# A transformer layer on eight cores: nine load slots for the first stage, more slots for good behind it, and plain float32 memory projections

## Chip, cores and metric

One Trainium2 chip, all eight of its cores, one launch. Each core computes 64 of the 512 positions by itself; nothing is exchanged between cores. The metric is the device time of the slowest core in microseconds (us), as the median of several runs; lower is better.

## What is computed

Everything is float32. The reference, cut to what matters here:

```python
h = rmsnorm(x, norm_mix)
q_a, f_a, i_a, g_a, q_b, k_b, v_b, gate_a, gate_b = split(h @ w_in)   # w_in 2048 x 9728
o_a = hgrn2_mixer(q_a, f_a, i_a, g_a, lb, hg_norm)      # gated recurrence over all earlier positions
o_b = swa_mixer(q_b, k_b, v_b, positions, sw_sinks)     # sliding window of 128 positions
merged = sigmoid(gate_a) * (o_a @ w_proj_a) + sigmoid(gate_b) * (o_b @ w_proj_b)
x = x + merged @ w_out
x = x + cross_attn(rmsnorm(x, norm_x), rmsnorm(mem, norm_mem), wq_x, wk_x, wv_x, wo_x)  # 256 memory rows
hf = rmsnorm(x, norm_ffn)
x = x + (silu(hf @ w_gate) * (hf @ w_up)) @ w_down       # 2048 -> 5632 -> 2048
return rmsnorm(x, norm_final)
```

## The kernel before

Every weight matrix is cut into **blocks** of 512 columns, a block into **tiles** of four groups of 128 rows (128 partitions x 8 KB, 1 MB), and a tile into two **pieces** of two row groups. A list that Python makes ahead of time, `_order`, is the order of all pieces; `TILES` (256 of them) and `PIECES` (512, numbered from 0) follow from it. SyncE loads the tiles in that order into 8 KB slots of on-chip memory; TensorE multiplies the pieces in that order and counts `piece_done` up by one behind each. A slot is named by its place in KB. `PLACE_FREE[n]` is the last piece that must be done before tile n may go into its slot; SyncE waits for exactly that (L503) and then issues the load (L512). So TensorE's progress through the pieces paces the loads.

The blocks are of two kinds.

- **Window blocks** `f` and `i` (two each) need all 512 positions in front of the core's own (four row tiles of x), because the recurrence is rebuilt in every core. They, `kv` (last row tile alone) and the memory blocks `mk`, `mv` (two row tiles of `mem`) are *split*: weight and operand are each written as a high and a low part in the faster float32r form (ScalarE makes the high part in L814, VectorE the low part in L1042), and TensorE adds three products, high*high, high*low and low*high (L618). A piece of `f` or `i` is 24 such matmuls, one of `kv` 6, one of `mk` or `mv` 12. The high parts sit in a ring of three buffers, `HI_KB`.
- **Own blocks** (all others) need the core's 64 positions alone. They are multiplied in plain float32 with 64 columns of weights loaded; even and odd row groups go to the lower and the upper half of a bank and run at the same time (L606). An own piece is two matmuls, of which the trace shows two records each.

The stages, in the order of the pieces:

1. **Window stage**, pieces 0 to 151: 32 pieces of `f` and `i`, and among them, by an even share, 120 others (`kv`, `qb`, `qa`, `ga`, `gA`, `gB`). The first eight are `f` alone. Recurrence, rotary embedding and sliding-window attention run on ScalarE and VectorE beside it, with small matmuls in between (`decay`, `level`, `state` and so on); `plan()` sets by a table behind which piece each engine does which step. Seven slots (`ALWAYS_KB`, 64 to 104 and 136) serve this stage.
2. **Own stage**, pieces 152 to about 250: `pb` (with the second `state` and the recurrence's output, `scan_out`, in it), `pa`, `wo` with the `mk` pieces strewn in, half of `mv`, `xq`, the other half of `mv`, `xo`. Places 144, 152, 112, 120, 160 and 168 become slots once `state` and `scan_out` are done, 32 to 56 are slots for a few tiles only, since the split memory operand `mem_op` (32 KB) takes them.
3. **Feed-forward stage**: 11 times `fg` and `fu`, then 4 blocks `dn`; 19 slots by then.

GpSimd issues the small constant loads, `x_own` (the core's rows of x) and the eight parts of `mem`.

```python
SPLIT_BLOCKS = ("f", "i", "kv", "mk", "mv")
HI_KB = (128, 132, 180)
BETWEEN_KB = (32, 40, 48, 56)
ALWAYS_KB = tuple(range(64, 112, SLOT)) + (136,)
```

## Time and profile before

| | |
|---|---|
| time, median of 3 runs | 916.26 us (914.98 to 916.72) |
| the profiled execution's own time | 918.62 us |
| its span on the slowest core (core 1) | 917.1 us; the eight cores 909.3 to 917.1 us |
| TensorE busy | 780.4 us (85%), 3488 matmul records |
| VectorE, ScalarE, GpSimd busy | 257.4 us (28%), 203.0 us (22%), 11.5 us (1%) |
| bytes moved | 278.69 MB, 277.48 MB of them read, mean 304 GB/s over the span |

The span runs from the first to the last instruction of a core. The own time of the profiled execution is 1.5 us longer than the span, and 2.4 us longer than the median of the other runs. A busy TensorE is not one at its peak: the granted clock is shown apart, as a share of 2.4 GHz.

### The profile page before, as it was taken

Reading aid. Unit: us, or ns where it says so; the run is one execution under the profiler, and the core shown is the slowest. Engines: PE = TensorE matmul, PEld = TensorE weight load, DVE = VectorE, ACT = ScalarE, POOL = GpSimd, SP = SyncE. Lnnn points to the kernel's source line nnn. Section 1 sums busy time; section 2 is a strip of 40 time slices with the busy share of each in tenths; the row PEclk is TensorE's granted clock in tenths of the full one; section 3 lists DMA queues with packets and bytes.
Section 4 is the critical chain, followed back from the end, with each engine's and each line's share of the span. In section 5 each row is a group of like instructions: output and inputs, shape, how many; then the busy total and the mean of one; then the engine's idle time right before and its main releaser. Section 6 shows DMA issues by size and latency. Waiting matters only on the chain.

```text
span 917.1 us, 10488 instructions; the slowest of 8 cores (909.3 to 917.1 us)
## 1 busy us (share of the span) xinstructions
PE 780.4 (85%) x3488; PEld 398.6 (43%) x3488; DVE 257.4 (28%) x399; ACT 203.0 (22%) x305; POOL 11.5 (1%) x25
## 2 busy tenths in 40 slices
PE   4988999999999999899999999997676675866653
PEld 3866555555666666335456743332222221211110
DVE  3857111624444420564232231211111110000001
ACT  3764111612142113352132221110000000000001
POOL 2000000000000000000000000000000000000000
PEclk9999999999999999788888779999999998899997
DMA  9954889998798998999999999999999999999993
GB/s 263 348 198 132 262 259 309 292 286 259 251 306 248 289 332 278 316 344 344 342 330 338 329 301 343 342 346 323 343 344 345 331 341 328 339 342 338 334 335 122
DMA packets 39553, 278.69 MB, mean 304 GB/s; under 512 B 4624, under 2 KB 4656, under 8 KB 6480
## 3 DMA queue, kind: packets, MB, share of 16 engines
q1 hardware_dynamic: 38176, 273.17, 90.5%
q0 software_dynamic: 1328, 4.86, 2.1%
q8 instruction: 32, 0.52, 0.2%
q14 instruction: 17, 0.14, 0.0%
HBM read 277.48 MB, written 0.52 MB: 303 GB/s over the span
## 4 chain that ended last, share of the span: by engine, by line
PE 60%; DMA 20%; SPq 14%; ACT 2%; issue 2%; DVE 1%; DVEq 0%; ACTq 0%; POOLq 0%
PE psum L618 26%; PE psum L606 26%; SPq L512 14%; DMA raw<-in_w_down 11%; DMA raw<-in_w_up 4%; DMA raw<-in_w_gate 4%; PE psum L751 2%; PE psum L654 1%; PE psum L664 1%; DMA gains<-in_gains 1%; PE psum L687 1%; ACT keys L852 0%; PE psum L789 0%; ACT high L814 0%; PE psum L736 0%
## 5 line engine op out<-in xcount | busy, mean ns | idle before, releaser
L606 PE MATMUL psum<-raw,hx 128*64 128x512 f32 x736 | 175.3, 611 | 46.5 <-DMA raw<-in_w_up 27.3
L618 PE MATMUL psum<-high,hl 128*128 128x512 f32 x544 | 136.4, 402 | 18.7 <-ACT high L814 18.7
L606 PE MATMUL psum<-raw,act_op 128*64 128x512 f32 x352 | 87.6, 618 | 49.8 <-DMA raw<-in_w_down 49.8
L618 PEld LDWEIGHTS psum<-high,hl 128*128 128x128 f32 x544 | 102.1, 192 | 55.2 <-issue 34.2
L952 ACT ACTIVATE part<-psum 64x512 f32<-64x512 f32 x57 | 33.8, 592 | 402.7 <-PE psum L606 395.9
L606 PEld LDWEIGHTS psum<-raw,hx 128*64 128x64 f32 x736 | 51.9, 138 | 157.4 <-issue 156.3
L606 PE MATMUL psum<-raw,own_op 128*64 128x512 f32 x448 | 104.8, 599 | 0.0
L1042 DVE TENSOR_TENSOR low<-raw,high 128x1024 fp32r<-128x1024 f32 x56 | 67.9, 1222 | 56.9 <-ACT high L814 55.6
L606 PEld LDWEIGHTS psum<-raw,act_op 128*64 128x64 f32 x352 | 25.6, 139 | 110.2 <-issue 110.1
L814 ACT ACTIVATE high<-raw 128x1024 fp32r<-128x1024 f32 x56 | 58.1, 1050 | 63.5 <-DMA raw<-in_w_in 43.0
L618 PE MATMUL psum<-low,hl 128*128 128x512 f32 x272 | 68.4, 390 | 2.2 <-DVE low L1042 2.2
L618 PEld LDWEIGHTS psum<-low,hl 128*128 128x128 f32 x272 | 50.8, 188 | 13.7 <-issue 3.4
L606 PEld LDWEIGHTS psum<-raw,own_op 128*64 128x64 f32 x448 | 30.9, 136 | 52.2 <-issue 50.9
L1316 DVE TENSOR_TENSOR part<-psum,part 64x512 f32<-64x512 f32 x12 | 8.2, 681 | 147.4 <-ACT part L952 147.4
L618 PE MATMUL psum<-high,mem_op 128*128 128x512 f32 x128 | 37.7, 444 | 0.0
L606 PE MATMUL psum<-raw,m_op 128*64 128x512 f32 x128 | 37.0, 710 | 0.0
L1341 DVE TENSOR_TENSOR ff_u<-psum,part 64x512 f32<-64x512 f32 x11 | 7.5, 682 | 101.2 <-ACT part L952 101.2
L618 PEld LDWEIGHTS psum<-high,mem_op 128*128 128x128 f32 x128 | 26.8, 218 | 15.0 <-issue 10.4
L606 PE MATMUL psum<-raw,ob 128*64 128x512 f32 x64 | 18.6, 719 | 3.8 <-DVE part L1309 3.8
L618 PE MATMUL psum<-low,mem_op 128*128 128x512 f32 x64 | 19.5, 433 | 0.0
L1294 DVE COPY act_op<-psum 128x256 f32<-128x256 f32 x11 | 4.7, 425 | 52.6 <-PE psum L751 52.6
L1337 DVE TENSOR_TENSOR ff_g<-psum,part 64x512 f32<-64x512 f32 x11 | 7.5, 683 | 36.4 <-ACT part L952 36.4
(218 smaller groups left out, 539.1 us busy)
## 6 DMA issues: line engine op xcount, KB each, us to landing
raw<-in_w_in SPq DMA_DIRECT2D x76, 1024.0 KB, 9.0
raw<-in_w_gate SPq DMA_DIRECT2D x44, 1024.0 KB, 32.4
raw<-in_w_up SPq DMA_DIRECT2D x44, 1024.0 KB, 31.7
raw<-in_w_down SPq DMA_DIRECT2D x44, 1024.0 KB, 34.1
raw<-in_w_out SPq DMA_DIRECT2D x16, 1024.0 KB, 16.0
raw<-in_w_proj_b SPq DMA_DIRECT2D x8, 1024.0 KB, 16.0
raw<-in_w_proj_a SPq DMA_DIRECT2D x8, 1024.0 KB, 11.6
x_raw<-in_x_win SPq DMA_DIRECT2D x8, 512.0 KB, 22.1
```

The lines of the kernel that those rows point to most:

```text
L512: sp.dma_start(raw[n][:, 0:m * N], w[:, k0 * N:(k0 + m) * N]).then_inc(sem, 16)
L606: last = pe.matmul(bank[BANK[b]][rows, :], own_operand(b, k), raw[n][:, f], start=k < 2, stop=k >= rows_of(b) - 2)
L618: last = pe.matmul(bank[o], stat_op, w, start=p == FIRST[b] and half == 0 and k == 0 and i == 0, stop=p == END[b] and half == 1 and k == k ...
L654: last = pe.matmul(bank[6 + t % 2], lhs, o[rows, j, :], start=j == t and x == 0, stop=j == LAST and x == 1)
L664: last = pe.matmul(bank[6 + c][:, h * DV:(h + 1) * DV], keys[rows, t, c * N + h * P:c * N + (h + 1) * P], vals[c][rows, t, h * DV:(h + 1) ...
L687: last = pe.matmul(bank[6 + n % 2][upper, f], l[:, f], r[:, f], start=True, stop=True)
L751: last = pe.matmul(bank[6 + i % 2][:, k * OWN:(k + 1) * OWN], src[rows, first + k * P:first + (k + 1) * P], twice[rows, :], start=True, st ...
L814: act.activation(high[HI_PLACE[i]][:, 0:m * N], raw[n][:, col:col + m * N], ACT.Copy).then_inc(hi_ready, 1)
L952: act.activation(part[to, :], bank[BANK[b]][other, :], ACT.Copy).then_inc(part_ready, 1)
L1042: dve.tensor_tensor(low[n][:, f], raw[n][:, f], high[HI_PLACE[SPLIT[q]]][:, 0:m * N].bitcast(F32), ALU.subtract).then_inc(lo_ready, 1)
L1316: dve.tensor_tensor(t, s, t, ALU.add).then_inc(sum_kept, 1)
L1337: dve.tensor_tensor(ff_g[to, :], s, t, ALU.add).then_inc(sum_kept, 1)
```

## The change

- **Order of the pieces.** Behind the first eight `f` pieces come eight of `qb` and then two of `f` with `kv` among them, once more the same, and then groups of 2 window pieces and 10 or 11 own ones. `pb` is mixed in with the own pieces of this stage instead of following it. Behind the window stage (whose last `i` piece is now 156) and the rest of `pb` stand all of `mk` and half of `mv`, then `pa`, `wo`, `xq`, the rest of `mv`, `xo`. `wo` and `mk` are no longer mixed.
- **Slots.** The constants move from 204 to 180, which makes 204 and 212 slots from the start: nine instead of seven. The high parts have two buffers instead of three. Places 32 to 56 are slots for good once the window's operand there is used up, 128 once the window stage ends, 24 for one tile. In the feed-forward stage 21 slots are in use.
- **Memory projections.** `mem` is loaded at once into `mem_op` (16 KB, in ScalarE's queue, four parts), VectorE multiplies it by its gains in place (8 times), and TensorE multiplies it with the raw weights in plain float32 and 128 columns of weights loaded (L564 of the new kernel): no high and low parts for `mk`, `mv` and `mem`, 4 matmuls in a piece instead of 12.
- **Queues.** GpSimd issues nothing any more. ScalarE's queue issues `gains` (first of all), `mem`, `x_own` and the final gains; SyncE issues the other constants behind tiles 3 and 7.
- **Small moves.** The operand parts of x are made three parts ahead (`H_AHEAD`), the recurrence's output goes to banks 6 and 7 instead of 0 and 1, and some steps stand a piece later.

The diff, cut to its core:

```diff
+    heavy = pieces_of([t for b in (("f", 0), ("f", 1), ("i", 0), ("i", 1)) for t in tiles_of(b)])
+    keys = pieces_of(tiles_of(("kv", 0)))
+    first, second, *light = [pieces_of(tiles_of((name, c))) for name, n in (("qb", 2), ("qa", 2), ("ga", 2), ("gA", 4), ("gB", 4), ("pb", 4)) for c in range(n)]
+    light = [piece for block in light for piece in block]
+    order = heavy[:X_PARTS]
+    for i, own in ((0, first), (2, second)):
+        order += own
+        for j in (i, i + 1):
+            order += heavy[X_PARTS + j:X_PARTS + j + 1] + keys[2 * j:2 * j + 2]
+    rest = heavy[X_PARTS + 4:]
+    groups = len(rest) // 2 + 1
+    for i in range(groups):
+        order += light[i * len(light) // groups:(i + 1) * len(light) // groups] + rest[2 * i:2 * i + 2]
...
-_behind = pieces_of([t for c in range(4) for t in tiles_of(("pb", c))])
-_order = _window + _behind + pieces_of([t for c in range(4) for t in tiles_of(("pa", c))]) + output_phase()
+_values = pieces_of(tiles_of(("mv", 0)))
+_order = _window + pieces_of(tiles_of(("mk", 0))) + _values[:4] + pieces_of([t for name in ("pa", "wo") for c in range(4) for t in tiles_of((name, c))]
+                                                                          + tiles_of(("xq", 0))) + _values[4:]
...
-SPLIT_BLOCKS = ("f", "i", "kv", "mk", "mv")
+SPLIT_BLOCKS = ("f", "i", "kv")
-HI_KB = (128, 132, 180)
+HI_KB = (128, 132)
...
-ALWAYS_KB = tuple(range(64, 112, SLOT)) + (136,)
+WINDOW_KB = (32, 40, 48, 56)
+KEYS_TURNED_KB, HIGH_SLOT_KB, MERGED_KB = 24, 128, 0
+ALWAYS_KB = tuple(range(64, 112, SLOT)) + (136, 204, 212)
...
+H_AHEAD = 3
...
-        C0 = 204
+        C0 = 180
...
+                    if n == KT // CK - 1:
+                        sp.dma_start(ident[:, :], a["ident"]).then_inc(S("ident_in"), 16)
+                        sp.dma_start(twice[:, :], a["twice"]).then_inc(S("ident_in"), 16)
+                        sp.dma_start(stage[:, 0], a["after"]).then_inc(S("after_in"), 16)
+                        sp.dma_start(bound_in[:, :, :], a["hg_lower"]).then_inc(S("bound_in"), 16)
...
+                        if b[0] in ("mk", "mv"):
+                            for k in range(k0, k0 + m):
+                                for t in range(MT):
+                                    last = pe.matmul(bank[(0 if b[0] == "mk" else 2) + t], mem_op[:, k, t * P:(t + 1) * P], raw[n][:, col + (k - k0) * N:col + (k - k0 + 1) * N],
+                                                     start=k == 0, stop=k == KT - 1)
+                            last.then_inc(piece_done, 1)
+                            return
...
+                def mem_load():
+
+                    act.wait_ge(piece_done, window_done(MEM_END_KB) + 1)
+                    for i in range(X_PARTS // 2):
+                        rows = slice(2 * i * PK, 2 * (i + 1) * PK)
+                        act.dma_start(mem_op[:, rows], a["mem"][:, rows]).then_inc(S("mem_in"), 16)
...
+                act.dma_start(gains[:, :], a["gains"]).then_inc(S("gains_in"), 16)
                 for q in SPLIT_BEHIND[-1]:
+                    h_high(q)
                     split_high(q)
+                h_high(H_AHEAD - 1)
```

How far SyncE may have gone follows from the table of slots. With the last `i` piece done (151 before, 156 now) 84 tiles may have been issued before, 92 now, of which the last three wait for that very piece. With piece 251 done it is 145 before and 147 now. Between pieces 163 and 183 the table releases tiles 97 to 101 at once (all behind `scan_out`) and then one tile every two pieces.

What this does to the order of the instructions is shown at three places; each row is one or more matmuls or loads in a row (x4: four of them), `raw_N` is tile N - 44, and a row ends in the shape that is written.

**TensorE, behind the last piece of the first `f` block.** Before, `kv` (rows of 4 and 2 matmuls) follows at once:

```order
L618 MATMUL psum<-high_329,hl 128x512 x16
L618 MATMUL psum<-low_303,hl 128x512 x8
L618 MATMUL psum<-high_330,hl 128x512 x4
L618 MATMUL psum<-low_304,hl 128x512 x2
L618 MATMUL psum<-high_328,hl 128x512 x4
L618 MATMUL psum<-low_304,hl 128x512 x2
L618 MATMUL psum<-high_329,hl 128x512 x4
L618 MATMUL psum<-low_305,hl 128x512 x2
L618 MATMUL psum<-high_330,hl 128x512 x4
L618 MATMUL psum<-low_305,hl 128x512 x2
L618 MATMUL psum<-high_328,hl 128x512 x4
L618 MATMUL psum<-low_306,hl 128x512 x2
```

In the changed kernel four tiles of `qb` come first (a row each), and `kv` stands in twos behind an `f` piece:

```order
L583 MATMUL psum<-high_321,hl 128x512 x16
L583 MATMUL psum<-low_303,hl 128x512 x8
L571 MATMUL psum<-raw_48,own_op 64x512 x4
L571 MATMUL psum<-raw_49,own_op 64x512 x4
L571 MATMUL psum<-raw_50,own_op 64x512 x4
L571 MATMUL psum<-raw_51,own_op 64x512 x4
L583 MATMUL psum<-high_320,hl 128x512 x16
L583 MATMUL psum<-low_304,hl 128x512 x8
L583 MATMUL psum<-high_321,hl 128x512 x4
L583 MATMUL psum<-low_305,hl 128x512 x2
L583 MATMUL psum<-high_320,hl 128x512 x4
L583 MATMUL psum<-low_305,hl 128x512 x2
```

Sixteen own matmuls (8 pieces) now stand between the last piece of `f` block 0, on whose results ScalarE works, and the next piece that needs a high and a low part.

**TensorE, end of the window stage.** Before, from the first `state` step on; `ob` marks `pb` pieces, `vals,keys` are the two `state` steps:

```order
L664 MATMUL psum<-vals_336,keys 128x128 x16
L606 MATMUL psum<-raw_119,own_op 64x512 x2
L618 MATMUL psum<-high_328,hl 128x512 x16
L618 MATMUL psum<-low_319,hl 128x512 x8
L606 MATMUL psum<-raw_120,ob 64x512 x4
L664 MATMUL psum<-vals_337,keys 128x128 x16
L606 MATMUL psum<-raw_121,ob 64x512 x4
L606 MATMUL psum<-raw_122,ob 64x512 x2
```

In the changed kernel:

```order
L571 MATMUL psum<-raw_119,ob 64x512 x4
L571 MATMUL psum<-raw_120,ob 64x512 x4
L571 MATMUL psum<-raw_121,ob 64x512 x2
L629 MATMUL psum<-vals_327,keys 128x128 x16
L583 MATMUL psum<-high_320,hl 128x512 x16
L583 MATMUL psum<-low_319,hl 128x512 x8
L583 MATMUL psum<-high_321,hl 128x512 x16
L583 MATMUL psum<-low_319,hl 128x512 x8
L571 MATMUL psum<-raw_121,ob 64x512 x2
L571 MATMUL psum<-raw_123,ob 64x512 x4
L571 MATMUL psum<-raw_124,ob 64x512 x2
L629 MATMUL psum<-vals_328,keys 128x128 x16
```

Five pieces of `pb` now stand ahead of the last `i` pieces, which stand together.

**TensorE, behind the recurrence's output.** Before (`o_nat` marks the two turns of the gated output):

```order
L606 MATMUL psum<-raw_122,ob 64x512 x2
L606 MATMUL psum<-raw_123,ob 64x512 x4
L606 MATMUL psum<-raw_124,ob 64x512 x4
L606 MATMUL psum<-raw_125,ob 64x512 x4
L606 MATMUL psum<-raw_126,ob 64x512 x2
L751 MATMUL psum<-twice,o_nat 128x64 x4
L606 MATMUL psum<-raw_126,ob 64x512 x2
L751 MATMUL psum<-twice,o_nat 128x64 x4
L606 MATMUL psum<-raw_127,ob 64x512 x4
L606 MATMUL psum<-raw_128,oa 64x512 x4
```

In the changed kernel (`mem_op` rows are `mk` and `mv` pieces):

```order
L571 MATMUL psum<-raw_125,ob 64x512 x2
L571 MATMUL psum<-raw_126,ob 64x512 x4
L571 MATMUL psum<-raw_127,ob 64x512 x4
L564 MATMUL psum<-raw_128,mem_op 128x512 x4
L600 MATMUL psum<-ones,mem_sum 128x1 x2
L564 MATMUL psum<-raw_128,mem_op 128x512 x4
L564 MATMUL psum<-raw_129,mem_op 128x512 x4
L714 MATMUL psum<-twice,o_nat 128x64 x4
L564 MATMUL psum<-raw_129,mem_op 128x512 x4
L714 MATMUL psum<-twice,o_nat 128x64 x4
L564 MATMUL psum<-raw_130,mem_op 128x512 x8
L564 MATMUL psum<-raw_131,mem_op 128x512 x8
```

The turns of the gated output stand three and four pieces behind the last `pb` piece instead of among them, with plain float32 memory pieces around them, and `pa` begins only behind 12 memory pieces.

## Rows read from the trace of the kernel before

**Rows 1.** The page's 40 slices of 22.9 us: TensorE, granted clock, DMA share, GB/s.

```profile
PE   4988999999999999899999999997676675866653
...
PEclk9999999999999999788888779999999998899997
DMA  9954889998798998999999999999999999999993
GB/s 263 348 198 132 262 259 309 292 286 259 251 306 248 289 332 278 316 344 344 342 330 338 329 301 343 342 346 323 343 344 345 331 341 328 339 342 338 334 335 122
```

**Rows 2.** Windows, core 1: stretch, length, busy PE, PEld, DVE, ACT, POOL, clock, DMA share, GB/s.

```profile
0.00:353.00 353.00, 331.84 (x1590) 212.71 (x1592) 141.93 (x211) 113.98 (x148) 10.97 (x24) 1.00 0.87 270
353.00:380.00 27.00, 22.29 (x114) 10.66 (x116) 8.15 (x13) 13.02 (x20) 0.00 (x0) 0.97 0.88 276
380.00:548.00 168.00, 165.48 (x660) 89.83 (x656) 59.88 (x95) 46.42 (x87) 0.00 (x0) 0.78 0.99 333
353.00:548.00 195.00, 187.77 (x772) 100.49 (x772) 68.03 (x108) 59.44 (x106) 0.00 (x0) 0.81 0.97 325
548.00:903.00 355.00, 258.90 (x1121) 84.81 (x1120) 43.28 (x70) 26.62 (x45) 0.53 (x1) 0.98 0.99 336
```

**Rows 3.** The chain that ended last, core 1: start us, us, what.

```profile
1.56 8.20 DMA gains<-in_gains
...
13.69 39.70 PE psum L618 x168
...
171.69 4.44 PE psum L606 x20
176.13 5.67 PE psum L618 x24
...
347.27 5.70 PE psum L618 x24
...
414.13 3.37 PE psum L618 x12
...
482.48 2.14 PE psum L758 x16
...
548.09 16.52 PE psum L606 x68
...
868.92 34.09 DMA raw<-in_w_down
903.14 1.95 PE psum L606 x8
```

**Rows 4.** SyncE's queue in order of time: start us, us to the last issue.

```profile
319.05 28.64 SPq L512 DMA_DIRECT2D raw<-in_w_proj_b  x8
...
546.95 8.01 SPq L512 DMA_DIRECT2D raw<-in_w_up  x4
```

**Rows 5.** Windows, core 1, around the drop of the clock.

```profile
380.00:392.00 12.00, 12.00 (x38) 5.34 (x36) 6.23 (x13) 3.53 (x8) 0.00 (x0) 0.50 1.01 341
392.00:396.00 4.00, 4.00 (x22) 1.40 (x20) 2.80 (x7) 2.07 (x6) 0.00 (x0) 1.00 1.02 342
398.00:523.00 125.00, 124.27 (x499) 70.39 (x496) 42.74 (x63) 34.11 (x59) 0.00 (x0) 0.81 0.99 340
533.00:556.00 23.00, 23.00 (x102) 9.65 (x100) 8.32 (x18) 7.37 (x16) 0.00 (x0) 0.81 0.95 308
560.00:600.00 40.00, 40.00 (x196) 14.83 (x194) 9.83 (x15) 5.05 (x9) 0.00 (x0) 1.00 1.00 343
```

**Rows 6.** Windows, core 6, the same stage.

```profile
398.00:504.00 106.00, 104.72 (x498) 60.99 (x496) 41.96 (x61) 34.10 (x59) 0.00 (x0) 1.00 0.99 341
512.00:556.00 44.00, 43.94 (x222) 17.63 (x220) 13.91 (x27) 9.96 (x20) 0.00 (x0) 1.00 1.00 341
```

**Rows 7.** Spans and mean granted clocks of cores 1 and 6.

```profile
core 1: 917.1 us, clock 0.945
...
core 6: 909.3 us, clock 0.974
```

**Rows 8.** Waits of TensorE, 353 to 380 us.

```profile
PE psum L606 <- DVE part L1309: 3.8, 1, 3.8
```

**Rows 9.** Issue to landing of the parts of x.

```profile
DMA to landing us min/median/max: 3.9/22.1/29.7
```

**Rows 10.** Issue to landing of the weight tiles (L512).

```profile
DMA to landing us min/median/max: 4.8/16.0/40.1
```

**Rows 11.** Timeline, 23 to 34 us: third piece of `f`, and the first use of `bound_in`.

```profile
23.04 1.06 ACT L814 ACTIVATE high<-raw 128x1024 fp32r<-128x1024 f32 x1 [3.16 <-DMA raw<-in_w_in]
...
26.03 3.79 PE L618 MATMUL psum<-high,hl 128*128 128x512 f32 x16
...
33.17 1.23 DVE L1104 TENSOR_TENSOR bound_in<-bound_in 128x1024 f32<-128x1024 f32 x1 [0.17 <-DVE x_raw L1092]
```

**Rows 12.** Waits of TensorE, 0 to 76 us: total, times, longest.

```profile
PE psum L618 <- ACT high L814: 17.5, 3, 13.7
PE psum L618 <- DVE low L1042: 2.2, 3, 1.9
```

**Rows 13.** The page's groups: own pieces of `hx`, busy us, mean ns.

```profile
L606 PE MATMUL psum<-raw,hx 128*64 128x512 f32 x736 | 175.3, 611 | 46.5 <-DMA raw<-in_w_up 27.3
```

More of the change, by code:

```diff
@@ L77, in window_phase @@
 def window_phase():
-    window = pieces_of([t for b in (("f", 0), ("f", 1), ("i", 0), ("i", 1)) for t in tiles_of(b)])
-    light = pieces_of([t for name, n in (("kv", 1), ("qb", 2), ("qa", 2), ("ga", 2), ("gA", 4), ("gB", 4)) for c in range(n)
-                       for t in tiles_of((name, c))])
-    order = []
-    used = 0
-    for i, piece in enumerate(window):
-        share = max(0, i + 1 - X_PARTS) * len(light) // (len(window) - X_PARTS)
-        order += light[used:share]
-        used = share
-        order.append(piece)
@@ L90, in window_phase @@
-    return order
-def output_phase():
-    keys, values = [pieces_of(tiles_of((name, 0))) for name in ("mk", "mv")]
-    output = pieces_of([t for c in range(4) for t in tiles_of(("wo", c))])
-    share = len(output) // len(keys)
-    order = []
-    for i, key in enumerate(keys):
-        own = output[i * share:(i + 1) * share]
-        order += own[:-1] + [key] + own[-1:]
-    half = len(values) // 2
-    return order + values[:half] + pieces_of(tiles_of(("xq", 0))) + values[half:]
+    heavy = pieces_of([t for b in (("f", 0), ("f", 1), ("i", 0), ("i", 1)) for t in tiles_of(b)])
@@ L193 @@
     PLACE.append(_kb)
-BETWEEN_USED = max([LAST_PIECE[n] for n in range(BETWEEN_TILL) if PLACE[n] in BETWEEN_KB], default=0)
 KEYS_PLACE_FROM = min(n for n, kb in enumerate(PLACE) if kb in KEYS_KB)
@@ L287, in plan @@
     at(behind(e, 64 + 3 * NL), ("state", 0), pe=-1)
+    m = window_done(MEM_END_KB) + 2
+    at(m, ("mem_load",))
+    for i in range(X_PARTS):
+        at(m + 8 + i, ("mem_squares", i))
     x = END["i", 1]
     at(x, ("values", 1))
-    at(x + 3, ("state", 1), pe=-1)
-    at(x + 5, ("scan_out",))
-    at(x + 6, ("scan_square",))
-    at(x + 7, ("mean", "o"), act=1)
-    at(x + 9, ("root", "o"), ("scan_gate",))
+    at(x + 4, ("state", 1))
+    at(x + 6, ("scan_out",))
+    at(x + 7, ("scan_square",))
+    at(x + 8, ("mean", "o"), act=1)
+    at(x + 10, ("root", "o"), ("scan_gate",))
+    at(FIRST["mk", 0], ("mean", "mem"), ("root", "mem"))
     for c in range(2):
-        at(x + 14 + c, ("turn", "oa", c), pe=-1)
+        at(FIRST["mk", 0] + 2 + c, ("turn", "oa", c))
     for b in OWN_BLOCKS:
@@ L310, in plan @@
                 at(END[name, c] + EVAC + 4, ("turn", kind, c), pe=1)
-    w = x + MEM_SPLIT_FROM
-    for k in range(KT):
-        at(w + k, ("mem_split", k))
-    w = w + KT + 4
-    for i in range(X_PARTS):
-        at(w + i, ("mem_squares", i))
-    w += X_PARTS
-    at(w + 3, ("mean", "mem"), pe=-1, act=1)
-    at(w + 5, ("root", "mem"))
     at(END["wo", 3] + EVAC + 4, ("mean", "x1"), act=1)
@@ L557, in operand_wait @@
                     elif name in ("mk", "mv"):
[L558 removed]
+                        pe.wait_ge(S("mem_scaled"), (k + m) // PK)
                     elif name == "xo":
```

170 lines of the change are left out of this document (78 added, 92 removed).

## The prediction

> **What bounds the kernel now.** I read the 40 slices first [rows 1]. The last line shows the shape: until about 380 us the DMA engines move 132 to 348 GB/s, and from then to the last slice 301 to 346. The line of TensorE shows the other side: full until about 600 us, two thirds full behind. So the kernel has three parts. Until 353 us TensorE has all the work and the loads wait for slots, from about 600 us on TensorE waits for loads, and between them both look busy.
>
> The windows put numbers on this [rows 2]: 270 GB/s up to 353 us (the last `i` piece, whose 5.70 us begin at 347.27 [rows 3]), 333 in 380 to 548, 336 in 548 to 903. At 903.1 us the last load has landed, and 917.1 - 903.1 = 14.0 us of tail follow [rows 3].
>
> Which of the two sets the pace of the middle? SyncE's queue tells. TensorE starts piece 252 at 548.09 us [rows 3], and the load that piece 251 releases (tile 144, the first of the last four `fu` tiles in the row) is issued at 546.95 [rows 4]: the queue has no slot in hand and is waiting for TensorE. So on core 1 the end is the start of piece 252, call it T, plus 355 us in which the rest comes at 336 GB/s, plus 14 us: T + 369. Core 6 shows the other case. Its clock is 1.00 where core 1 has 0.81 [rows 5, 6], and although 150 us at a clock higher by 0.19 are worth 28 us of TensorE's time, it ends only 7.8 us earlier [rows 7], with its loads at 341 GB/s: there the DMA engines are the bound.
>
> The clock matters, then. TensorE works at full clock until it idles 3.8 us for a bank [rows 8], is at 0.50 in 380 to 392 (its level of 1.2 GHz), at 1.00 (2.4 GHz) for some 4 us, and at 0.81 from about 397 to 556 [rows 5]. From 353 to 548 it is busy 187.77 us at a mean of 0.81 [rows 2], which is 152 us of work at full clock.
>
> **The change, part by part.** Prices at full clock: an own piece is a fifth of 4.44 us, 0.89; an `f` or `i` piece 5.67; a split memory piece 12/24 of that, 2.83 (3.37 at 0.81) [rows 3].
>
> *Start.* ScalarE and VectorE wait for `gains`, which take 8.20 us and land at 9.76 [rows 3]. From ScalarE's queue they should land as other small or early loads do, 3.9 us or more [rows 9], so that the first weight tile (issue about 1.5, 4.8 us [rows 10]) is then last, at 6.3. That would be 3.5 us. But the third piece's high part waits until 23.04 for its tile, and the piece starts at 26.03 [rows 11]; with 1.06 us for the high part only 1.9 us are to be had. I take 2; the bounds are 0 and 3.5. `bound_in` now lies in SyncE's queue behind tile 3, some 9.5 MB deep, about 30 us at 336 GB/s; it is first used at 33.17 [rows 11], so it costs nothing, with little to spare.
>
> *kv.* Between 60 and 76 us TensorE waits 17.5 + 2.2 - 13.7 = 6.0 us for high and low parts [rows 12], because eight short pieces follow on each other while ScalarE also does the sigmoids. Eight `qb` pieces (7.1 us) now cover those. With two high buffers a `kv` piece still waits for the one two places ahead: about 1.1 us for ScalarE and 1.2 for VectorE against 1.4 us of TensorE. I take 3.5 us of gain; bounds 0 and 6.
>
> *pb.* Five of its pieces move ahead of the last `i` piece: 5 x 0.89 = 4.4 us more. The last `i` piece then ends at 353.0 + 4.4 - 2 - 3.5 = 352 us. In pairs the `i` pieces have their high parts made during ten own pieces (8.9 us), so two buffers cost nothing there.
>
> *Slots.* At 352 us 92 tiles may be issued, three of them just then, and about half a tile is on its way: 88.5 landed against 83.5 before. Check: 83.5 x 1.049 MB + 7.7 MB of other inputs is 95.3 MB, and 353 us x 270 GB/s is 95.3 [rows 2]. Five tiles at 3.12 us (1.049 MB at 336 GB/s) are 15.6 us of loading, if the loads are the bound. The dip to 276 GB/s in 353 to 380 [rows 2] should go too, as three tiles are released at 352 and five behind `scan_out`.
>
> *Memory projections.* The nearest row of plain float32 with 128 columns of weights is the turn of the keys: 16 records of 128 columns in 2.14 us at 0.81 [rows 3], 0.109 us each at full clock, so 0.435 for 512 columns and 8 x 0.435 = 3.48 us a piece. Against 2.83 that is 0.65 x 16 = +10.4 us. Bounds: 8 records at the own pieces' pace of 0.222 would be 1.78 a piece (-17 us), records of 0.611 us, the mean of an own record [rows 13], one behind the other, 4.9 (+33). I take the row of the same form. VectorE and ScalarE lose the splits of 16 pieces and of `mem` and gain 8 short steps; nobody waits for them there, so that counts nothing.
>
> *The wait at the scan.* The 3.8 us for a bank [rows 8] came because VectorE stood in the chain of the gated output while `pb` needed its sum. Now `mk` pieces follow, which use other banks, and `pa` comes about 45 us later. The idle time goes, and with it, I expect, the stretch at 0.50, which cost 6.3 us of 12.6. No new wait takes its place: `mk` needs banks 0 and 1 (values copied during four `pb` pieces) and `mem_scaled` (made 20 pieces earlier).
>
> *Sum for TensorE.* From 352 us to T it has 152 - 4.4 + 10.4 = 158 us of work at full clock. I let the 0.81 begin at 397 us as before: 45 us of work are done by then, the other 113 take 113/0.8125 = 139, and the gap in the cross attention costs about 5 more (2.7 idle, 2.3 for its low clock): T = 397 + 139 + 5 = 541. The same sum on the kernel before gives 548. With two more slots, 6.2 us of loads are already done at T: the end is 541 + 369 - 6.2 = 904 us of span, 13 less. The profiled execution's own time is 1.5 us over its span and 2.4 over the median, so that is **903 us** against 916.26.
>
> **The rivals.**
> *Full clock (B).* If the low clock came from the idle gap, then without the gap 0.81 may come late or not at all. T = 352 + 158 + 5 = 515, and then the loads bound: 88.5 tiles + 7.2 MB = 100.0 MB landed at 352, 177.5 MB left, 204 us at 341 GB/s [rows 6] and 321 at 336 make 525, with the tail a span of 891, a time of 890. For it: the window stage ran 353 us at 1.00 [rows 2], and 560 to 600 too [rows 5]. Against it: core 1 was at 1.00 and dense when 0.81 began, 5 us behind the return of the clock.
> *The low level from the last window piece on (C).* 158/0.8125 + 5 = 199.5, T = 551.5, span 914, time 913. The gains ahead of it are then nearly eaten by float32 projections in a slow clock. For it: dense work, saturated loads and no pause from 352 on.
> The Trainium skill, "TensorE: Matmul & The Clock Gate", "Part 1: The HAM clock gate", says that a die with three cores in dense matmuls is held at 13/16 of the clock as long as the load lasts. Of the own stage the trace agrees with the level (0.81), of the window stage it does not (1.00); by that rule alone C or the next case would come.
> *Slower than before (D).* The same level reaches into the window stage, where every piece is on the path. Each microsecond of work there then takes 1.23. From C there are 2.8 us to the old 917.1, so it decides once the level begins 12 us of work ahead of the last `i` piece, about 340 us; from 200 us on, the last `i` piece ends at 387, T is 586.5 and the span 949. For it: loads and TensorE are closer together there than before, with 284 GB/s wanted instead of 270. Against it: in the 15th slice the loads ran at 332 GB/s beside a full TensorE, and its clock has the page's highest digit, 9 [rows 1].
>
> **How the numbers follow.** The forecast (A) 0.50, B 0.27, C 0.13, D 0.10. A's own range is 897 to 912: onset of 0.81 between 352 and 420 us, start and `kv` at their bounds. The range of 888 to 915 takes in B and C and leaves out D and the bad end of the float32 price. About 0.2% (1.8 us) is what can be told from no change: A, B and half of C are faster, 0.84; same 0.06; slower 0.10.
>
> **What would show it.** The last `i` piece ends at about 352 us, with 284 GB/s up to there (100.0 MB; before 270). No wait of TensorE for a bank or part between there and the cross attention. A float32 memory piece takes about 3.5 us at full clock. The queue issues the load behind piece 251 just as TensorE gets there (A, C), or TensorE waits for loads before it (B). Wrong I would be if the window stage ended behind 358 us (two high buffers too few, or late constants), if a memory piece cost 4.9 us, or if the loads stood still during them because the ring of slots is full, which in A they do for some tiles.

## The result: slower, 943.5 us against 916.3

The changed kernel took 943.5 us (median of 5 runs, 937.9 to 977.6) where the kernel before takes 916.26 (914.98 to 917.45). In some runs, the one of 977.6 us among them, the cores of one die have a lower mean clock than those of the other; the ratio without such runs is 1.022 with an interval of 1.015 to 1.030, and run again on another chip the changed kernel had 1.023 (1.021 to 1.025). The forecast was 903 with a range of 888 to 915: wrong in sign, by 40 us.

The execution that was profiled has a span of 936.3 us on its slowest core and an own time of 937.9. The spans and clocks of its cores:

```profile
core 0: 936.3 us, clock 0.946
core 1: 931.0 us, clock 0.943
core 2: 920.4 us, clock 0.967
core 3: 920.2 us, clock 0.967
core 4: 917.4 us, clock 0.970
core 5: 921.0 us, clock 0.969
core 6: 919.2 us, clock 0.969
core 7: 914.2 us, clock 0.969
```

Two things show already. Cores 0 and 1 are at 0.945 and the slowest; but the other six, at the clock that core 6 had before (0.97 [rows 7]), take 914 to 921 us and not less than before [rows 7]. So there are two losses: one at equal clock, and one by the clock. Before, the low clock was there as well: three of the four pairs of neighbouring cores (0 to 5) had a mean of 0.940 to 0.945 in the profiled execution, and yet ended at 914.7 to 917.1 us. What is new is what the low clock costs.

The 40 slices of the changed kernel (core 0, 23.4 us each; TensorE, granted clock, DMA share, GB/s) answer to [rows 1]:

```profile
PE   5799999999999978999999999976666665866663
...
PEclk9999999999998875888999999999999999799998
DMA  8978789988787991797499999999999999999993
GB/s 270 327 250 266 262 274 314 314 266 286 237 279 234 304 344 70 251 342 292 138 339 348 346 331 339 345 346 329 343 346 346 324 346 333 345 336 343 344 326 128
```

The GB/s go up and down as in [rows 1] at first, but slice 16 (351 to 374 us) stands at 70 and slice 20 (445 to 468 us) at 138. The clock falls from the 13th slice on, not from the 17th.

### The profile page after: what moved, and what is told of

Same layout as the page of the kernel before. It is cut to its first block, busy times and chain, and to the rows that moved or that the text cites. A ratio compares the mean times of both kernels' runs of the same rounds, so it can differ in the third digit from the quotient of the medians.

```text
span 936.3 us, 10212 instructions; the slowest of 8 cores (914.2 to 936.3 us)
## 1 busy us (share of the span) xinstructions
PE 788.3 (84%) x3424; PEld 392.0 (42%) x3424; DVE 237.0 (25%) x376; ACT 181.4 (19%) x273; POOL 0.2 (0%) x4
## 4 chain that ended last, share of the span: by engine, by line
PE 53%; DMA 24%; SPq 16%; ACT 3%; issue 2%; DVE 2%; ACTq 0%; DVEq 0%
PE psum L571 21%; PE psum L583 17%; SPq L481 15%; DMA raw<-in_w_down 12%; DMA raw<-in_w_gate 7%; PE psum L564 7%; DMA mem_op<-in_mem 3%; DMA bound_in<-in_hg_lower 2%; PE psum L714 2%; PE psum L629 2%; PE psum L619 1%; ACT high L775 1%; SPq L464 1%; DVE low L1016 1%; PE psum L652 1%
## 5 line engine op out<-in xcount | busy, mean ns | idle before, releaser
L583 PE MATMUL psum<-high,hl 128*128 128x512 f32 x544 | 139.2, 408 | 13.9 <-ACT high L775 13.0
L583 PEld LDWEIGHTS psum<-high,hl 128*128 128x128 f32 x544 | 105.4, 197 | 45.8 <-issue 24.3
L583 PE MATMUL psum<-low,hl 128*128 128x512 f32 x272 | 71.6, 404 | 6.1 <-DVE low L1016 6.1
L564 PE MATMUL psum<-raw,mem_op 128*128 128x512 f32 x128 | 64.7, 665 | 0.0
L583 PEld LDWEIGHTS psum<-low,hl 128*128 128x128 f32 x272 | 53.3, 197 | 18.3 <-issue 7.3
L1016 DVE TENSOR_TENSOR low<-raw,high 128x1024 fp32r<-128x1024 f32 x40 | 48.4, 1224 | 37.7 <-ACT high L775 36.3
L775 ACT ACTIVATE high<-raw 128x1024 fp32r<-128x1024 f32 x40 | 41.3, 1050 | 35.2 <-PE psum L583 25.7
L1298 DVE TENSOR_TENSOR part<-psum,part 64x512 f32<-64x512 f32 x12 | 8.2, 682 | 138.8 <-ACT part L929 138.7
L564 PEld LDWEIGHTS psum<-raw,mem_op 128*128 128x128 f32 x128 | 26.2, 210 | 33.8 <-issue 33.6
L571 PE MATMUL psum<-raw,m_op 128*64 128x512 f32 x128 | 28.7, 596 | 0.0
L1291 DVE TENSOR_TENSOR part<-psum,part 64x512 f32<-64x512 f32 x8 | 5.5, 689 | 78.9 <-ACT part L929 78.7
## 6 DMA issues: line engine op xcount, KB each, us to landing
raw<-in_w_out SPq DMA_DIRECT2D x16, 1024.0 KB, 14.2
```

The source lines that it names most:

```text
L564: last = pe.matmul(bank[(0 if b[0] == "mk" else 2) + t], mem_op[:, k, t * P:(t + 1) * P], raw[n][:, col + (k - k0) * N:col + (k - k0 + 1) ...
L571: last = pe.matmul(bank[BANK[b]][rows, :], own_operand(b, k), raw[n][:, f], start=k < 2, stop=k >= rows_of(b) - 2)
L583: last = pe.matmul(bank[o], stat_op, w, start=p == FIRST[b] and half == 0 and k == 0 and i == 0, stop=p == END[b] and half == 1 and k == k ...
L775: act.activation(high[HI_PLACE[i]][:, 0:m * N], raw[n][:, col:col + m * N], ACT.Copy).then_inc(hi_ready, 1)
L1016: dve.tensor_tensor(low[n][:, f], raw[n][:, f], high[HI_PLACE[SPLIT[q]]][:, 0:m * N].bitcast(F32), ALU.subtract).then_inc(lo_ready, 1)
```

## Where the time went

**At full clock: a wait in ScalarE's queue.** Windows of core 2 (columns as in [rows 2]); its last `i` piece ends at 377 us, its last `xo` piece at 535:

```profile
0.00:377.00 377.00, 343.57 (x1608) 223.62 (x1608) 154.12 (x231) 123.27 (x160) 0.20 (x4) 0.96 0.83 269
340.00:360.00 20.00, 14.70 (x77) 8.88 (x73) 15.38 (x24) 9.62 (x11) 0.00 (x0) 0.76 0.73 260
360.00:377.00 17.00, 17.00 (x65) 13.79 (x64) 0.00 (x0) 0.60 (x1) 0.00 (x0) 0.77 0.20 60
377.00:535.00 158.00, 155.28 (x650) 70.49 (x648) 32.60 (x60) 25.85 (x55) 0.00 (x0) 0.99 0.97 323
535.00:920.40 385.40, 271.77 (x1172) 90.14 (x1168) 50.37 (x86) 32.31 (x58) 0.00 (x0) 0.97 0.97 327
```

Before, the stage ended at 353 us with 270 GB/s [rows 2]; the forecast was 352 with 284. Here TensorE is busy 343.57 of 377 us and its clock drops to 0.76. The waits of core 2 between 280 and 385 us (total, times, longest) say for what:

```profile
ACT mem_squared L943 <- DMA mem_op<-in_mem: 21.5, 1, 21.5
DVE mem_total L1078 <- ACT mem_squared L943: 19.9, 1, 19.9
...
PE psum L652 <- DVE level_z L1213: 9.5, 1, 9.5
...
PE psum L571 <- DVE gates L1287: 4.2, 1, 4.2
```

`mem` is issued by ScalarE at 307.5 us (core 0), beside the weight tiles of up to nine slots, and its last part lands over 20 us later. ScalarE's step that squares it (L943) is only eight pieces behind the issue, and everything behind that step on ScalarE waits as well, in order. The timeline of ScalarE on core 2, where nothing stands between 325 and 333.53 us:

```profile
333.53 0.63 ACT L943 ACTIVATE mem_squared<-mem_op 128x512 f32<-128x512 f32 x1 [21.49 <-DMA mem_op<-in_mem]
334.78 0.63 ACT L943 ACTIVATE mem_squared<-mem_op 128x512 f32<-128x512 f32 x1 [0.62 <-DVE mem_total L1078]
335.31 0.61 ACT L877 ACTIVATE level_z<-level_z 128x512 f32<-128x512 f32 x1
```

The third row is the exponential of `level_z` that TensorE needs through VectorE (L1213): 9.5 us of idle TensorE, 4.2 more for `gates`, and the lower clock (0.76 in 340 to 377 us) behind the idle time. TensorE is late, so SyncE's queue finds the slots taken. Its waits on core 2 between 280 and 470 us:

```profile
SPq L472 <- PE psum L583: 51.2, 5, 22.4
SPq L472 <- PE psum L564: 41.9, 6, 8.3
```

**At full clock, smaller: `bound_in`.** From the chain of waits of core 0 (start us, us, what):

```profile
14.72 21.52 DMA bound_in<-in_hg_lower
37.47 1.23 DVE low L1016
38.84 19.81 PE psum L583 x80
```

It lands at 36.24 us and is first used on VectorE ahead of a low part (L1016). Waits of VectorE and TensorE on core 0, 0 to 80 us (total, times, longest):

```profile
DVE bound_in L1086 <- DMA bound_in<-in_hg_lower: 8.0, 1, 8.0
...
PE psum L583 <- DVE low L1016: 5.8, 1, 5.8
```

The forecast said "it costs nothing, with little to spare". It came 3 us behind the first use of before (33.17 [rows 11]), and VectorE was ready for it 8.0 us earlier, at 28.4 us. The clock fell too (mean 0.96 in 20 to 60 us, where before it was 1.00).

**By the clock.** Windows of core 0 of the changed kernel around its stretch at 0.81:

```profile
280.00:290.00 10.00, 10.00 (x59) 5.01 (x58) 3.99 (x4) 4.37 (x5) 0.00 (x0) 1.00 0.99 308
290.00:295.00 5.00, 5.00 (x20) 3.98 (x19) 3.77 (x10) 2.49 (x4) 0.00 (x0) 0.81 1.02 334
295.00:440.00 145.00, 136.04 (x542) 79.99 (x541) 39.31 (x69) 24.90 (x36) 0.00 (x0) 0.77 0.77 261
...
452.00:500.00 48.00, 48.00 (x224) 19.41 (x224) 10.75 (x18) 5.95 (x12) 0.00 (x0) 1.00 0.85 281
```

TensorE was full and at 1.00 before it, and it came at about 290 us; before, the same level began at about 397 us [rows 5]. Where the time is lost, the first and last start (us) of the window's low parts and of the `xo` pieces show, cores 0 and 2:

```profile
L583 PE MATMUL psum<-low,hl x272: 387/389/767, 16.6 to 379.4; 128*128 128x512 f32 x136
L571 PE MATMUL psum<-raw,ox x32: 592/592/1112, 540.1 to 549.8; 128*64 128x512 f32 x32
...
L583 PE MATMUL psum<-low,hl x272: 387/389/763, 17.2 to 377.0; 128*128 128x512 f32 x136
L571 PE MATMUL psum<-raw,ox x32: 592/592/1115, 525.5 to 535.0; 128*64 128x512 f32 x32
```

At the end of the window stage core 0 is only 2.4 us behind core 2 (and core 1, at 376.7, not at all), though its clock has been low since 290 us: core 2 stands idle for `mem` meanwhile. At the end of `xo` it is 14.8 us behind, at the end of the span 15.9. So in this execution the low clock costs time behind the last `i` piece. In executions without the wait for `mem`, or with the level from 236 us on, it costs time ahead of it (below).

## The experiments

Fourteen experiments ran, on four chips: e1 to e4 on one, e5 to e8 on a second, e9 to e12 on a third, e13 and e14 on a fourth. The kernel before ran beside each group, with medians of 922.79, 922.15, 922.13 and 922.41 us. The clock comes and goes in **pairs of cores** (0 and 1, 2 and 3, ...), and a run's time is that of its slowest pair, so the table takes pairs apart: a pair counts as full when its mean clock is 0.962 or more, as low when it is below; a die with a core below 0.925 is left out. Each entry is the number of pairs and the median of their spans (the slower core of a pair). On full pairs the kernel before has 919.2 to 919.6 us on all four chips, so full pairs can be compared across them. `W` is the start of the last matmul of the last `i` piece on full cores of the profiled execution.

| kernel | time, all runs | full pairs | low pairs | W |
|---|---|---|---|---|
| before, four chips | 922 | 196: 919.4 | 8: 920 to 946 | |
| changed (e7) | 943.85 | 13: 925.9 | 9: 941.2 | 369 to 379 |
| e1 squares later | 940.41 | 7: 903.5 | 13: 929.7 | 352, 353 |
| e2 `bound_in` first | 941.21 | 8: 922.2 | 8: 939.3 | 369, 375 |
| e3 both | 931.92 | 5: 899.4 | 11: 924.7 | all low |
| e4 both, strewn | 921.17 | 18: 899.8 | 28: 917.1 | 348 to 352 |
| e5 seven slots | 926.75 | 21: 908.4 | 15: 925.0 | 352 to 362 |
| e6 old window | 922.58 | 20: 913.1 | 2: 928.3 | 357 to 359 |
| e8 before, gains first | 923.32 | 44: 919.7 | 2: 922.7 | 352 to 356 |
| e9 `kv` together | 934.85 | 20: 913.6 | 4: 936.1 | 363 to 366 |
| e10 one by one | 917.38 | 20: 902.0 | 4: 927.7 | 351 to 353 |
| e11 old window, strewn | 914.55 | 23: 912.0 | 1: 931.6 | 357 to 359 |
| e12 one by one, strewn | 920.69 | 21: 897.4 | 5: 919.1 | 351 to 354 |
| e13 `kv` together, one by one, strewn | 909.51 | 19: 907.0 | 1: 931.3 | 361 to 364 |
| e14 is e12 again | 921.94 | 24: 897.5 | 4: 920.4 | 351 to 353 |

### The wait for `mem` and `bound_in`: e1, e2, e3, e7

```diff
# e1, on the changed kernel
-        at(m + 8 + i, ("mem_squares", i))
+        at(m + 20 + i, ("mem_squares", i))
# e2, on the changed kernel
-                        sp.dma_start(bound_in[:, :, :], a["hg_lower"]).then_inc(S("bound_in"), 16)
...
                 act.dma_start(gains[:, :], a["gains"]).then_inc(S("gains_in"), 16)
+                act.dma_start(bound_in[:, :, :], a["hg_lower"]).then_inc(S("bound_in"), 16)
# e3: both; e7: the changed kernel, unedited
```

> The changed kernel with one edit: ScalarE's and VectorE's eight steps on mem stand 12 pieces later, so that ScalarE's queue does not stand still while mem is on its way (19.6 to 21.5 us in the changed kernel). Theory 1 (the wait in ScalarE's queue holds up the level chain and the last i pieces): TensorE's waits of 4.6 to 9.5 us for the level chain and 4.2 us for VectorE go, the last i piece ends at about 355 us instead of 374 to 380, a time some 20 us shorter, about 920. Theory 2 (it is the block of twelve float32 memory pieces, during which the slots run full and the loads stand still): the last i piece may end earlier, but the loads then stand still as much longer later, time within 5 us of the changed kernel's 938 to 943.

> The changed kernel with one edit: bound_in is loaded by ScalarE's queue right behind gains, not by SyncE behind the fourth weight tile. Theory 1 adds: VectorE stood 8.0 us for bound_in in its queue, and TensorE 5.8 us behind that at 33 us, with a low clock after it. So f block 0 ends near 58 us instead of 65.2, and what comes later moves by 5 to 7 us; the wait for mem stays: 931 to 937. Theory 2: no change of the time, since the loads and slots of the later stage bound it.

> Both edits. Theory 1: the sum, 25 to 28 us less than the changed kernel, 910 to 915, below the kernel before; the last i piece ends near 350 us. Theory 2: 930 or more.

> The changed kernel itself, unedited, on the same chip as the others. Both theories of the wait: cores at full clock end at 917 to 923 (the wait for mem in ScalarE's queue costs them about 20 us against e3_both's 899), cores with 0.81 in the window stage at 934 to 944. If the 0.81 comes by the chip rather than by the kernel, its share of low pairs follows that of the other kernels of this job; if by the kernel, it is high (over 1 in 3) here too while the kernel before has it in under 1 of 10.

At full clock the two are plain, and they add: 925.9 (e7), 903.5 (e1, 22.4 less), 922.2 (e2, 3.7 less), 899.4 (e3, 26.5 less). e7 ran on another chip than e1 to e3; on their own chip the step from e2 to e3 is 22.8 us and that from e1 to e3 4.1. The windows of core 6 of e1, whose clock is at 1.00 from 220 to 500 us, answer to those of core 2 above:

```profile
0.00:353.20 353.20, 333.09 (x1608) 216.60 (x1608) 148.99 (x222) 120.79 (x156) 0.20 (x4) 0.99 0.88 281
353.20:512.30 159.10, 156.52 (x650) 71.36 (x648) 38.08 (x69) 28.27 (x59) 0.00 (x0) 0.98 1.00 334
512.30:902.30 390.00, 271.00 (x1172) 89.61 (x1168) 50.41 (x86) 32.31 (x58) 0.00 (x0) 0.97 0.97 323
```

TensorE waits for nothing between 280 and 385 us there, its last `i` piece ends at 353.2, and 281 GB/s up to there are 99.2 MB (forecast: 352 us, 284 GB/s, 100.0 MB). The wait behind `bound_in` (5.4 us at the longest) is still in this execution; with both edits, full cores of e4 reach this point at 348 to 352 us. So without the wait for `mem` the window stage ends where the forecast put it, and without both waits the changed kernel is 20 us faster than the kernel before at full clock. But the times over all runs moved little (e1 was expected at about 920 and e3 at 910 to 915, and they took 940.41 and 931.92), since nearly every run had low pairs: 13 of 20 in e1, 8 of 16 in e2, 11 of 16 in e3, 9 of 22 in e7, and 6 of 18 in the first runs of the changed kernel; before had 8 of 204.

### The block of twelve memory pieces: e4

```diff
-_order = _window + pieces_of(tiles_of(("mk", 0))) + _values[:4] + pieces_of([t for name in ("pa", "wo") for c in range(4) for t in tiles_of((name, c))]
-                                                                          + tiles_of(("xq", 0))) + _values[4:]
+_keys = pieces_of(tiles_of(("mk", 0)))
+def strewn(name, own):
+    rest = pieces_of([t for c in range(4) for t in tiles_of((name, c))])
+    share = len(rest) // len(own)
+    return [piece for i, x in enumerate(own) for piece in rest[i * share:(i + 1) * share - 1] + [x] + rest[(i + 1) * share - 1:(i + 1) * share]]
+_order = _window + _keys[:4] + strewn("pa", _values[:4]) + strewn("wo", _keys[4:]) + pieces_of(tiles_of(("xq", 0))) + _values[4:]
```

`x_own_load` moves behind the last of these `mv` pieces; e1's and e2's edits are in it.

> Both edits, and only four memory pieces stand in a block: four values pieces are strewn into pa and four keys pieces into wo. Theory 1: as with both edits, within 3 us. Theory 2: the loads no longer stand still for 12 to 15 us in that block (105 GB/s in 440 to 460 us), so 6 us or more below the version with both edits.

At full clock it gave nothing here (899.8 for 899.4), at the low clock 7.6 us (917.1 for 924.7). A memory piece lasts 3.63 us on core 0 at full clock and frees half a tile, 144 GB/s; twelve in a row hold the slots, which I take for the dip to 138 GB/s in slice 20. It is not free at full clock in every order: from e10 to e12 below the same edit took 4.6 us off the full pairs of one chip (902.0 to 897.4), and core 0 loaded 337 GB/s between the last `i` piece and the last `xo` piece instead of 322. From the chain of waits of core 0 of the changed kernel:

```profile
517.17 3.63 PE psum L564 x8
```

### What brings the low clock into the window stage: e5, e6, e8, e9, e10, e13

In the profiled execution of e3, core 0, the level begins at 236 us and ends at 391, with TensorE full before, during and behind it:

```profile
230.00:235.00 5.00, 5.00 (x39) 2.63 (x40) 1.92 (x2) 2.23 (x4) 0.00 (x0) 1.00 0.93 233
...
240.00:385.00 145.00, 145.00 (x676) 94.35 (x672) 53.80 (x84) 37.62 (x51) 0.00 (x0) 0.81 0.79 250
...
395.00:400.00 5.00, 5.00 (x17) 2.27 (x14) 3.07 (x6) 0.12 (x1) 0.00 (x0) 1.00 1.04 329
```

The onsets seen in profiled executions lie at about 236 us (e1 to e5, e7, on some pairs) or 290 us (the changed kernel, e1, e3); the stretch lasts 155 to 160 us each time. With the level from 236 us on, low pairs end the window stage 20 us later than full ones of the same execution (e4: 371 for 348 to 352); with the level from 290 us on, 12 us later (e1: 364 and 365 for 352 and 353). Was it the two more slots?

```diff
# e5, on e3
-ALWAYS_KB = tuple(range(64, 112, SLOT)) + (136, 204, 212)
+ALWAYS_KB = tuple(range(64, 112, SLOT)) + (136,)
+EXTRA_KB = (204, 212)
...
-        elif _kb == HIGH_SLOT_KB:
+        elif _kb == HIGH_SLOT_KB or _kb in EXTRA_KB:
```

> e3_both with places 204 and 212 as slots only behind the window stage: seven load slots in it as before, everything else as in e3_both. If the two more slots (loads issued earlier, more of them in flight beside TensorE) bring the 0.81 clock into the window stage, pairs of cores with it there become as rare as in the kernel before (4 of 50 pairs in the runs of the last job, against 11 of 16 in e3_both), and the slowest core ends at 900 to 910. If it has nothing to do with the slots, 8 or more pairs in 16 have it, with 922 to 936 us there. Cores at full clock should lose two slots' worth of loads behind the window stage at most 6 us: 899 to 905.

No: 15 of 36 pairs are low, where 8 or more in 16 were expected if the slots have no part in it, and as few as before if they have; the changed kernel itself (e7) had 9 of 22 on the same chip. Two slots cost 9.0 us at full clock (908.4 for 899.4) where 6 at most was expected; on core 3 of e5 TensorE also waits 4.6 us for `gates` late in the window stage. Then the order of the window's pieces:

```diff
# e6, on e3: window_phase() of the kernel before, and
-_order = _window + pieces_of(tiles_of(("mk", 0)))
+_order = _window + pieces_of([t for c in range(4) for t in tiles_of(("pb", c))]) + pieces_of(tiles_of(("mk", 0)))
# e8, on the kernel before: gains first in ScalarE's queue instead of GpSimd's
-                pool.dma_start(gains[:, :], a["gains"]).then_inc(S("gains_in"), 16)
...
             def _(act):
+                act.dma_start(gains[:, :], a["gains"]).then_inc(S("gains_in"), 16)
```

> e3_both with the pieces of the window stage in the order of the kernel before (kv in one block behind the first f block, f and i pieces one by one with five own pieces between, pb behind the last i piece). If the new order (f and i pieces in pairs, no pause at kv) brings the 0.81 clock into the window stage, the low pairs become rare here, under 3 in 16, and the slowest core ends near 905 to 915. If the order has no part in it, 8 or more pairs in 16 are low. At full clock the kv stage should cost its 3.5 to 6 us again and pb 4.4 us less ahead of the last i piece: last i piece at 350 to 355, core at 900 to 906.

> The kernel before with one edit: gains are issued first of all in ScalarE's queue instead of GpSimd's. First matmul 2 us earlier than before (11.4 for 13.7). If the start is all it touches, the last i piece comes 2 us earlier (350 to 351) and the whole 1 to 2 us: ratio 0.998 to 1.000. If the loads bound the end anyway at full clock, nothing: 1.000. The share of pairs with 0.81 in the window stage stays that of the kernel before (under 1 in 10) unless an earlier start alone calls it.

The order is it: 2 of 22 pairs low in e6, where e5 and e7 have 24 of 58 on the same chip. Its time at full clock is 913.1 and not the expected 900 to 906: the stage ends 5 to 7 us later than in e4 and e10, and `pb` still stands behind it. The rest of the 13.7 us over e3 is not taken apart. e8 changed nothing that counts (1.001, interval 1.000 to 1.002), neither time nor clock. e9 and e10 take the order apart:

```diff
# e9, on e3
-    first, second, *light = [pieces_of(tiles_of((name, c))) for name, n in (("qb", 2), ("qa", 2), ("ga", 2), ("gA", 4), ("gB", 4), ("pb", 4)) for c in range(n)]
+    light = [pieces_of(tiles_of((name, c))) for name, n in (("qb", 2), ("qa", 2), ("ga", 2), ("gA", 4), ("gB", 4), ("pb", 4)) for c in range(n)]
...
-    order = heavy[:X_PARTS]
-    for i, own in ((0, first), (2, second)):
...
-    rest = heavy[X_PARTS + 4:]
+    order = heavy[:X_PARTS] + keys
+    rest = heavy[X_PARTS:]
# e10, on e3; light and heavy pieces in smaller shares
-    groups = len(rest) // 2 + 1
+    groups = len(rest) + 2
...
-        order += light[i * len(light) // groups:(i + 1) * len(light) // groups] + rest[2 * i:2 * i + 2]
+        order += light[i * len(light) // groups:(i + 1) * len(light) // groups] + rest[i:i + 1]
```

> e3_both with kv in one block right behind the first f block, as in the kernel before, and the f and i pieces in pairs as in the change. In e3_both 11 of 16 pairs of cores had 0.81 in the window stage, with the old order of the window (e6_old_window) 2 of 22. Theory P (the pause and low clock around kv keep the 0.81 away): low pairs become rare, under 1 in 5. Theory Q (the f and i pieces standing in twos call it): over half stay low, slowest core 925 to 935. At full clock the stage ends 3 to 6 us later than in e3_both (about 900), so near 905.

> e3_both with kv mixed among qb as in the change, but the f and i pieces behind it one by one with five or six own pieces between, and about a dozen pb pieces left behind the last i piece. Theory Q: low pairs become rare, under 1 in 5, and the slowest core is at full clock, 899 to 905. Theory P: over half stay low, 922 to 936. Both could hold in part: then e9_kv_together and this one both lie between.

Each alone has a lower share, 4 of 24 both times, so neither theory holds by itself. (No kernel with both parts of the new order ran on this chip.) `kv` together is the dear one: its waits are back (e9, core 0, 40 to 120 us, TensorE's waits: total, times, longest),

```profile
PE psum L578 <- ACT high L770: 4.7, 2, 3.6
PE psum L578 <- DVE low L1012: 2.3, 3, 1.8
```

where e3 has, on core 2 in 60 to 120 us,

```profile
PE psum L582 <- ACT high L774: 0.6, 1, 0.6
PE psum L582 <- DVE low L1016: 0.3, 2, 0.2
```

and e9 ends at 913.6 at full clock (expected near 905), e10 at 902.0. The last step is to join the parts:

```diff
# e11: e6 with the memory pieces strewn as in e4
# e12, e14: e10 with them strewn
# e13: e12 with e9's edit too (kv in one block, pb still mixed in)
```

> e6_old_window (old order of the window stage; 913 at full clock, low pairs rare) with the twelve memory pieces strewn among pa and wo as in e4_strewn, four left in a block. At full clock the loads bound behind the window, so strewing gave e4_strewn nothing over e3_both (900 and 899): 910 to 913 here. On cores with 0.81 it gave 7 us (917 for 925).

> e10_one_by_one with the memory pieces strewn as in e4_strewn. If theory Q holds this beats both kernels: all cores near 898 to 903, ratio 0.975 to 0.985. If theory P holds it equals e4_strewn: 917 to 920, ratio 0.998.

> e12_one_by_one_strewn with kv in one block behind the first f block. So far the low clock in the window stage came in about half of the pairs of cores where the order had both mixed kv and f/i in twos, in 4 of 24 and 9 of 50 where it had one of them, in 3 of 46 where it had neither. If the two add (theory R), this has it in about 1 of 15 pairs, and at full clock the pause at kv costs 5 us: 902 to 905, ratio 0.980 to 0.985, nearly every run. If kv's place does nothing once f and i stand one by one (theory S), 1 in 6 stay low, and 3 of 6 runs end near 925.

> e12_one_by_one_strewn once more, unedited, for its share of low pairs (5 of 26 before) and its ratio: 897 to 900 where all pairs are at full clock (ratio 0.976), 917 to 922 where one is not (0.998).

e12 and e14 are the fastest where all pairs keep the clock: 899 to 900 us in three runs, ratio 0.975 in e14 (interval 0.973 to 0.977, from its two such runs). But the other twelve runs had a pair at a lower clock, and their medians over all runs, 920.69 and 921.94, are no better than before. e13 costs 9.6 us more at full clock than e12 (907.0, expected 902 to 905) and had one low pair in 20: 909.51 us over all its runs, ratio 0.985 (0.984 to 0.987). It **beats both kernels**, 13 us under the one before. e11 (914.55) does too, by 8.

Counted together: 90 of 174 pairs low with both parts of the new order (first runs, e1 to e5, e7), 17 of 102 with one (e9, e10, e12, e14), 4 of 66 with neither (e6, e11, e13). Three cautions. The pairs of one run are not independent, so the step from 17 of 102 to 4 of 66 may be chance. The four with one part ran on other chips than those with both, so the step from half to a sixth may in part be the chip's; within one chip the order is compared once, e5 and e7 (24 of 58) against e6 (2 of 22) and e8 (2 of 46). And chips differ: on the chip of the first result the kernel before, with neither part, had three low pairs of four in its profiled execution, against 8 of 204 on the others. Low pairs are counted here wherever in the run the level came. On core 0 of e14 it came behind the window stage:

```profile
360.00:370.00 10.00, 10.00 (x56) 5.01 (x57) 1.57 (x3) 2.43 (x4) 0.00 (x0) 1.00 1.01 339
...
380.00:520.00 140.00, 139.22 (x446) 55.33 (x445) 19.88 (x39) 13.18 (x32) 0.00 (x0) 0.81 0.95 317
...
540.00:560.00 20.00, 20.00 (x105) 8.56 (x106) 5.92 (x15) 6.87 (x15) 0.00 (x0) 1.00 0.99 298
```

That core's last `i` piece ended at 352.0 us, yet its span is 918.9 where full ones have 894 to 900. So the new kernels pay for a low pair behind the window stage too: 22.9 us in e14, where e4's low pairs (in its profiled execution ahead of the last `i` piece) cost 17.3. In the kernel before a low pair cost less: core 1 started its last `xo` piece 22.4 us behind core 6 (539.2 against 516.8) and ended 7.8 us behind it, 917.1 against 909.3 [rows 7]. That it has fewer loads in hand, and so waits for them behind that point at either clock, is my reading; no run tests it.

## Right and wrong, by the prediction's own steps

- **Start.** Right: the first matmul is at 11.39 us, 2.3 earlier than before (forecast 2). But it did not reach the end of the window stage, as `bound_in` took it back.
- **`bound_in`.** Wrong: "it costs nothing, with little to spare". The estimate of 30 us in the queue gave an arrival that would do; it came at 36.24 where VectorE was ready at 28.4 us, and cost 3.7 to 4.1 us.
- **kv.** Right that the waits go: of 6.0 us in 60 to 76 us, 0.9 us is left for high and low parts in e3. Their worth (3.5 us, at most 6) was set low: taking `kv` together again cost 14.2 us in e9 against e3 and 9.6 in e13 against e12, and 10 to 13 us show already at the end of the window stage. The clock's drop behind the waits is in it (0.68 in 70 to 80 us on core 0 of e9).
- **The memory operand. This is the step that failed most.** The forecast counted what VectorE and ScalarE do for `mem` as nothing, "nobody waits for them there". It looked at their busy time, and not at the landing that ScalarE waits for with everything of the recurrence behind it in its queue: 22.4 us at full clock, more than the whole gain that was forecast (13).
- **Last `i` piece, bytes, slots.** Wrong in the changed kernel (377 for 352), right to 1 us without the wait for `mem` (353.2, 99.2 MB). That has some luck in it, as 3.7 to 4.1 us lost to `bound_in` stand against a `kv` gain set too low.
- **Memory projections.** 3.63 us a piece for 3.48: right. The slots did fill during them, as said under what would make it wrong; strewing the pieces gave 0 (e4) and 4.6 us (e12) at full clock and 7.6 at the low one.
- **The wait at the scan.** Right: core 2 is at 1.00 from 377 to 480 us, with no drop there.
- **The clock.** The second step that failed. A, "I let the 0.81 begin at 397 us as before", was given 0.50 and did not come: the level began at 290 us in the changed kernel's profile. D, given 0.10, did as far as the level reached into the window stage and the time was longer than before; the two low cores were 11 and 16 us behind core 2. But its reason, that each microsecond ahead of the last `i` piece takes 1.23, holds for e1 to e5 and e7; in the changed kernel's own profile the wait for `mem` hid that (0 to 2.4 us), and the loss came behind it. And D knew nothing of the larger loss, the 22.4 us at full clock. The full-clock case B said 891; on the chips of the experiments, where before is 10 us slower at full clock than core 6 of [rows 7] (919.4 against 909.3), e3 has 899 and e12 897. So B's sum for a core at full clock holds once the two waits are gone. Its reason for the full clock does not: the idle gap at the scan was gone, and 11 of 16 pairs of e3 were low all the same, three of the four in its profiled execution from 236 us on.

Put together from the table: 899.4 us at full clock without the two waits, 925.9 with them, 941.2 with them on a low pair, against 919.4 before. So the two waits alone turn a gain of 20 us at full clock into a loss of 6.5, and the low pair makes it 22. The forecast had neither wait, and priced the low clock at 13 us (903 against B's 890).

The Trainium skill, "TensorE: Matmul & The Clock Gate", "Part 1: The HAM clock gate", has a whole die held at 13/16, once three of its cores run dense matmuls and as long as the load lasts. The level agrees with these traces. Its reach and its end do not: cores 0 and 1 of the changed kernel fell to 0.81 at 290 us while cores 2 and 3 of their die stayed at 1.00 until they idled at 330, and it ended at 391 us in e3 with TensorE full before and behind. Runs in which all four cores of a die have a mean of 0.83 to 0.86 exist too (e14, 980.42 us), but none of them has a trace here.

What stays open: why pairs of `f` and `i` pieces and mixed `kv` go with the level coming earlier and more often, and how much of that is the chip. TensorE is busy in both orders, and no experiment here measured what the chip reacts to.

## What to carry to other kernels

Before a load is moved to a compute engine's queue, look where its first use stands in that same engine's order: the price is not the step's busy time, but its landing time under a full DMA queue, for all that is queued behind it (a wait of 19.6 to 21.5 us here). A version is to be judged core by core at equal clock before the median is believed: e1 took 22 us off full cores and 3 off the median. And work that is moved ahead of a bound should be priced at the low clock too, as the slowest of eight cores sets the time: 12 of 15 runs of e12 and e14 had such a pair.

## Seen of the hardware, and not expected

The level of 0.81 comes in pairs of neighbouring cores and lasts 155 to 160 us (236 to 391 in e3, 290 to about 450 in the changed kernel, 397 to about 557 before; in e14 from 372 to about 530, where TensorE idles). On core 0 of e3 the clock had been at 1.00 from the first matmul to 236 us, and was again behind 391 us with TensorE full. With the order of equal work its share went from 4 of 66 pairs to 90 of 174, on one chip from 2 of 22 to 24 of 58. And the small constant loads in SyncE's queue took 1.6 to 2.3 us each to issue at 9 to 15 us, behind the first weights, where a tile took 0.45 at 7.8 us; the tiles had it no better by then, the next four took 10.36 us together from 16.23 us on.
